# Sample rows of a trunk's GEMMs: unsplit fp32 on two column strips in place of two split terms

### What is the reference?

```python
def even_layer_prompt(x, g_mix, w_in, ...):      # and the same for the sample rows
    q, k, v, ga, u, vb, gb = split_even(rmsnorm(x, g_mix) @ w_in)
    ...
    return even_output(x, a, ga, bo, gb, w_out), ...

def odd_layer_sample(x, state, g_mix, w_in, w_out):
    q, k, v, g = split_ret(rmsnorm(x, g_mix) @ w_in, bsz, t)
    new_state, o = retention_chunk(state.astype(F32), q, k, v, retention_log_decay())
    return ret_output(x, o, g, w_out), new_state.astype(state.dtype)

def cross_attend(x, g, w_q, w_o, mem_k, mem_v):
    q = (rmsnorm(x, g) @ w_q).reshape(bsz, t, X_HEADS, X_HEAD_DIM)
    ...
    return x + o.astype(x.dtype) @ w_o
```

### What does the change do?

The sample rows are kept once, in fp32 (`xT_sample`, 64 columns per k). A group's sample block becomes two fp32 matmuls straight from `w_raw`: the first k on columns 0 to 63 of the array and rows 0 to 63 of the bank, the second k on 64 to 127. The two halves of the bank are still added by VectorE. The output projection of the cross attention keeps the split form with a tile of its own (`xT_sample_cross`). The splits of the sample rows on VectorE, and their copies on ScalarE where only the split needed them, go. Since TensorE now reads `w_raw`, the transfer into a slot waits for `w_used`, apart from the memory GEMMs and the slots that follow the cross output, where it waits for `lo_ready` as before.

```diff
-        xs = sb("xT_sample", [P, KT, 2 * NS], F32R)
+        xs = sb("xT_sample", [P, KT, NS])
+        xo = sb("xT_sample_cross", [P, XH, 2 * NS], F32R)
...
+            def last_read(L, g):
+
+                before = L.c + g - RING
+                cross_out = any(0 <= before - plan.groups[f"x{l}o"] < GPC for l in range(2))
+                return lo_ready if before < plan.groups["even"] or cross_out else w_used
+
             def group(L, g, w, k0, col, width=CW):
 
                 if not (L.k == 0 and L.c + g < RING):
-                    sp.wait_ge(lo_ready, L.at(g - RING + 1))
+                    sp.wait_ge(last_read(L, g), L.at(g - RING + 1))
...
             def chunk_a(L, h):
                 for g in range(GPC):
-                    sp.wait_ge(lo_ready, L.at(g - RING + 1))
+                    sp.wait_ge(last_read(L, g), L.at(g - RING + 1))
...
+            def sample_pair(slot, k, first, last, width=CW):
+
+                for kk in range(GK):
+                    strip = slice(NS * kk, NS * kk + NS)
+                    mm = pe.matmul(bank[NT][strip, 0:width], xs[:, k + kk, :], raw[:, slot, kk, 0:width], start=first, stop=last)
+                return mm
...
-                        for kk in range(GK):
+                        if t == NT and not cross_out:
+                            mm = sample_pair(slot, GK * order[g], g == 0, g == groups - 1, width)
+                        for kk in range(GK if t < NT or cross_out else 0):
...
                             else:
-                                pe.matmul(acc, xs[:, k, :], hi[:, kk, 0:width], start=first, stop=False)
-                                mm = pe.matmul(acc, xs[:, k, :], lo[:, kk, 0:width], start=False, stop=last)
+                                pe.matmul(acc, xo[:, k - k0, :], hi[:, kk, 0:width], start=first, stop=False)
+                                mm = pe.matmul(acc, xo[:, k - k0, :], lo[:, kk, 0:width], start=False, stop=last)
...
+                        if n == NT:
+                            mm = sample_pair(slot, GK * g, g == 0, g == GPC - 1)
+                        for kk in range(GK if n < NT else 0):
...
             def split_mix(half, g):
 
                 k = slice(GK * g, GK * g + GK)
                 act.wait_ge(mix_in[g], 32 * (half + 1))
-                copy(xl[:, k, :], xh[:, k, :].bitcast(F32))
-                copy(xs[:, k, 0:NS], xs[:, k, NS:2 * NS].bitcast(F32)).then_inc(mix_hi, 1)
+                copy(xl[:, k, :], xh[:, k, :].bitcast(F32)).then_inc(mix_hi, 1)
...
-            def lo_s(stage, c):
-                v.wait_ge(xt_hi_ready, plan.hi[stage, ("s", c)] + 1)
-                k = slice(4 * c, 4 * c + 4)
-                v.tensor_tensor(xs[:, k, NS:2 * NS], stgs[:, c], xs[:, k, 0:NS].bitcast(F32), ALU.subtract).then_inc(split_done, 1)
-
```

More of the change, by code:

```diff
@@ L268, in make_plan @@
     highs("n0", [(0, g) for g in range(GPC)] + late + [(1, GPC - 1), ("s", 3)])
-    splits("n0", [("s", c) for c in range(4)])
     weights("even", 11)
@@ L286, in make_plan @@
     xt("zt", order[4:])
-    highs("zt", order)
+    highs("zt", [n for n in order if isinstance(n, int)])
     weights("eout", 4)
@@ L294, in staged @@
         highs(st, [8, ("sp", 0), 9, ("sp", 1), ("s", 0), 10, ("sp", 2), 11, ("sp", 3), ("s", 1), ("s", 2)] + columns(3))
-        splits(st, [("sp", 0), ("sp", 1), ("s", 0), ("sp", 2), ("sp", 3), ("s", 1), ("s", 2), ("s", 3)])
+        splits(st, [("sp", g) for g in range(4)])
     staged("x0")
@@ L325, in make_plan @@
                 highs("n1", columns(n))
-                splits("n1", [("s", n)])
             weights("ret", 3 * RH)
@@ L625, in _, with gemm @@
         def _(pe):
-            def gemm(L, stage, tag, i=0, tiles=ALL, width=CW, groups=GPC, g0=0, between=None, parts=(xh, xl), order=range(GPC), k0=0):
+            def sample_pair(slot, k, first, last, width=CW):
[3 more added lines that the diff above has]
+                return mm
+            def gemm(L, stage, tag, i=0, tiles=ALL, width=CW, groups=GPC, g0=0, between=None, parts=(xh, xl), order=range(GPC), cross_out=False):
                 th, tl = parts
+                k0 = 12 if cross_out else 0
                 for g in range(groups):
@@ L665, in gemm_heads @@
                         head = slice(n * P, (n + 1) * P)
-                        for kk in range(GK):
+                        if n == NT:
+                            mm = sample_pair(slot, GK * g, g == 0, g == GPC - 1)
+                        for kk in range(GK if n < NT else 0):
                             k = GK * g + kk
                             first, last = g == 0 and kk == 0, g == GPC - 1 and kk == GK - 1
[L669 to L675, removed]
+                            pe.matmul(bank[n][:, :], hi[:, kk, head], xh[:, k, :], start=first, stop=False)
+                            pe.matmul(bank[n][:, :], hi[:, kk, head], xl[:, k, :], start=False, stop=False)
+                            mm = pe.matmul(bank[n][:, :], lo[:, kk, head], xh[:, k, :], start=False, stop=last)
                         if n == NT:
@@ L715, in xt_ready, with sample_ready @@
                     pe.wait_ge(*is_drained(stage, ("xt", name)))
+            def sample_ready(stage, c):
+                pe.wait_ge(xt_hi_ready, plan.hi[stage, ("s", c)] + 1)
             def split_ready(stage, name):
@@ L742, in first_use @@
                 elif n == NT and g % 2 == 0:
-                    split_ready(stage, ("s", g // 2))
+                    sample_ready(stage, g // 2)
             pe.wait_ge(consts_in, 16)
@@ L793, in n0_step @@
                 elif n == NT and g % 2 == 0:
-                    split_ready("n0", ("s", g // 2))
+                    sample_ready("n0", g // 2)
             base = plan.groups["even"]
@@ L1125, in first_columns @@
                                 else:
-                                    pe.matmul(bank[NT][:, :], xs[:, k, :], whi[:, g, kk, :], start=first, stop=False)
-                                    mm = pe.matmul(bank[NT][:, :], xs[:, k, :], wlo[:, g, kk, :], start=False, stop=last)
+                                    pe.matmul(bank[NT][:, :], xo[:, k - 12, :], whi[:, g, kk, :], start=first, stop=False)
+                                    mm = pe.matmul(bank[NT][:, :], xo[:, k - 12, :], wlo[:, g, kk, :], start=False, stop=last)
                             if t == NT:
@@ L1154, in cross @@
                 for n in range(1, 4 if l == 0 else 2):
-                    gemm(Lin(plan.groups[st + "o"]), st + "o", n, groups=2, g0=2 * n, k0=12,
+                    gemm(Lin(plan.groups[st + "o"]), st + "o", n, groups=2, g0=2 * n, cross_out=True,
                          between=lambda step: out_step(n, step))
@@ L1180, in last_columns @@
                                 else:
-                                    pe.matmul(acc[:, :], xs[:, k, :], hi[:, kk], start=first, stop=False)
-                                    mm = pe.matmul(acc[:, :], xs[:, k, :], lo[:, kk], start=False, stop=last)
+                                    pe.matmul(acc[:, :], xo[:, k - 12, :], hi[:, kk], start=first, stop=False)
+                                    mm = pe.matmul(acc[:, :], xo[:, k - 12, :], lo[:, kk], start=False, stop=last)
                         mm.then_inc(FULL("last", (t, n)), 1)
@@ L1358, in hi_s @@
                 act.wait_ge(*is_drained(stage, ("xt", ("s", c))))
-                copy(xs[:, 4 * c:4 * c + 4, 0:NS], stgs[:, c]).then_inc(xt_hi_ready, 1)
+                copy(xs[:, 4 * c:4 * c + 4], stgs[:, c]).then_inc(xt_hi_ready, 1)
             def column_his(stage, c, points, gains, steps, staged=False):
@@ L1393, in zt_hi @@
                 q = int(name[1])
-                copy(xs[:, 8 * q:8 * q + 8, 0:NS], bank_of("zt", ("xt", name))[:, :].rearrange("p (k n) -> p k n", n=NS)).then_inc(xt_hi_ready, 1)
+                copy(xs[:, 8 * q:8 * q + 8], bank_of("zt", ("xt", name))[:, :].rearrange("p (k n) -> p k n", n=NS)).then_inc(FREE("zt", ("xt", name)), 1)
             def rstd(n):
@@ L1813, in cross @@
                 act.wait_ge(*is_full(st, "oS"))
-                copy(xs[:, 12:16, 0:NS], bank_of(st, "oS")[:, 0:XH * NS].rearrange("p (h n) -> p h n", n=NS)).then_inc(xt_hi_ready, 1)
+                copy(xo[:, :, 0:NS], bank_of(st, "oS")[:, 0:XH * NS].rearrange("p (h n) -> p h n", n=NS)).then_inc(xt_hi_ready, 1)
                 if l == 1:
@@ L1921, in load_mix @@
                 act.dma_start(xh[:, k, :].bitcast(F32), src[:, :, 0:SEQ]).then_inc(mix_in[g], 16)
-                act.dma_start(xs[:, k, NS:2 * NS].bitcast(F32), src[:, :, SEQ:SEQ + NS]).then_inc(mix_in[g], 16)
+                act.dma_start(xs[:, k], src[:, :, SEQ:SEQ + NS]).then_inc(mix_in[g], 16)
             def split_mix(half, g):
@@ L2071, in third_columns @@
                 split_lo(stage, 1)
-                lo_s(stage, 0)
                 lo_k(stage, 10, gains)
@@ L2076, in third_columns @@
                 split_lo(stage, 3)
-                lo_s(stage, 1)
                 stage_s(stage, 2, gains)
```

(14 more changed lines are left out.)

### What did one profiled run look like?

The page is one execution under the profiler, slowest core; times in us unless marked ns, Lnnn a source line. Parts: engine busy times, 40 slices in busy tenths (PEclk is TensorE's granted clock), DMA queues, the critical chain, the costliest instruction groups (busy, mean ns, idle before and its releaser), DMA issues.

```text
span 3215.4 us, 41279 instructions
## 1 busy us (share of the span) xinstructions
PE 3166.4 (98%) x14931; PEld 2499.1 (78%) x14931; DVE 1022.2 (32%) x1787; ACT 994.3 (31%) x1515; POOL 1057.1 (33%) x444
## 2 busy tenths in 40 slices
PE   8999999999999999999999999999999999999997
PEld 6887777778888787777868777786877778888876
DVE  2202253323113523324142332414233350130337
ACT  6523343333323431222213122221312231122343
POOL 6633323222333233332323233232323323333321
PEclk9999999999999999999999999999999999999999
DMA  7433222223223343334334333434433373332233
GB/s 268 142 86 96 74 67 72 61 74 125 79 79 112 119 168 118 106 114 141 117 131 128 119 112 108 143 115 135 128 121 113 114 241 100 101 121 79 79 125 124
DMA packets 211009, 374.26 MB, mean 116 GB/s; under 512 B 20401, under 2 KB 59281, under 8 KB 207569
## 3 DMA queue, kind: packets, MB, share of 16 engines
q1 hardware_dynamic: 137744, 233.34, 23.4%
q10 hardware_dynamic: 73104, 138.57, 12.8%
HBM read 312.68 MB, written 60.16 MB: 116 GB/s over the span
## 4 chain that ended last, share of the span: by engine, by line
PE 94%; DVE 4%; ACT 1%; issue 1%; DVEq 0%; DMA 0%; ACTq 0%
PE bank L644 22%; PE bank L646 22%; PE bank L645 22%; PE bank L648 5%; PE bank L649 5%; PE bank L686 4%; PE bank L1254 2%; PE bank L1250 1%; PE bank L1216 1%; PE bank L1207 1%; PE bank L670 1%; PE bank L672 1%; PE bank L671 1%; PE bank L1246 1%; PE bank L903 1%
## 5 line engine op out<-in xcount | busy, mean ns | idle before, releaser
L621 POOL TENSOR_TENSOR w_lo<-w_raw,w_hi 128x1024 fp32r<-128x1024 f32 x440 | 1056.9, 2403 | 2117.1 <-ACT w_hi L1321 2116.5
L644 PE MATMUL bank<-w_hi,xT_hi 128*128 128x512 f32 (+1 forms) x2688 | 1096.4, 408 | 2.8 <-ACT R L1333 2.3
L646 PE MATMUL bank<-w_hi,xT_lo 128*128 128x512 f32 (+1 forms) x2688 | 1045.4, 389 | 0.0
L645 PE MATMUL bank<-w_lo,xT_hi 128*128 128x512 f32 (+1 forms) x2688 | 1042.1, 388 | 0.0
L1321 ACT ACTIVATE w_hi<-w_raw 128x1024 fp32r<-128x1024 f32 x440 | 466.2, 1060 | 1367.2 <-PE bank L649 1254.0
L644 PEld LDWEIGHTS bank<-w_hi,xT_hi 128*128 128x128 f32 x2688 | 506.0, 188 | 135.5 <-issue 41.0
L645 PEld LDWEIGHTS bank<-w_lo,xT_hi 128*128 128x128 f32 x2688 | 506.4, 188 | 106.4 <-issue 13.4
L646 PEld LDWEIGHTS bank<-w_hi,xT_lo 128*128 128x128 f32 x2688 | 505.1, 188 | 107.7
L648 PE MATMUL bank<-w_hi,xT_sample 128*128 128x512 f32 (+1 forms) x768 | 309.5, 403 | 0.0
L649 PE MATMUL bank<-w_lo,xT_sample 128*128 128x512 f32 (+1 forms) x768 | 297.6, 388 | 0.0
L1333 ACT ACTIVATE R<-bank 128x512 f32<-128x512 f32 (+5 forms) x230 | 115.0, 505 | 350.3 <-PE bank L686 280.0
(11 more groups left out here) (226 smaller groups left out, 2482.6 us busy)
## 6 DMA issues: line engine op xcount, KB each, us to landing
w_raw<-in_w_in_ret SPq DMA_DIRECT2D x128, 512.0 KB, 3.7
w_raw<-in_w_in_even SPq DMA_DIRECT2D x80, 512.0 KB, 3.6
w_raw<-in_w_in_ret SPq DMA_DIRECT2D x128, 256.0 KB, 3.0
R<-in_state_ret ACTq DMA_DIRECT2D x64, 512.0 KB, 5.2
out_ret_state_sample<-R ACTq DMA_DIRECT2D x64, 512.0 KB, 3.4
w_raw<-in_w_out_ret SPq DMA_DIRECT2D x64, 512.0 KB, 3.6
w_raw<-in_w_out_even SPq DMA_DIRECT2D x32, 512.0 KB, 3.6
mix_scratch<-R ACTq DMA_DIRECT2D x16, 576.0 KB, 3.3
```

What stands on the lines that cost most here:

```text
L621: pool.tensor_tensor(wlo[:, s], raw[:, s], whi[:, s].bitcast(F32), ALU.subtract).then_inc(lo_ready, 1)
L644: pe.matmul(acc, th[:, k, tok], hi[:, kk, 0:width], start=first, stop=False)
L645: pe.matmul(acc, th[:, k, tok], lo[:, kk, 0:width], start=False, stop=False)
L646: mm = pe.matmul(acc, tl[:, k, tok], hi[:, kk, 0:width], start=False, stop=last)
```

### How long did it take before?

| what | value |
|---|---|
| time, median of 3 runs | 3217.06 us (3215.24 to 3220.32) |
| profiled execution: time, span | 3217.2 us, 3215.4 us |
| granted TensorE clock | 0.996 |
| PE busy | 3166.4 us, 98% |
| PEld / DVE / ACT / POOL busy | 78% / 32% / 31% / 33% |
| chain that ended last | PE 94%, DVE 4%, ACT 1%, issue 1% |
| DMA | 374.26 MB, mean 116 GB/s |

### Did it help?

The kernel now needs 7.5% more time.

The changed kernel takes 3458.35 us (median of 4 runs, 3455.5 to 3461.08) against 3216.15 us: ratio 1.0749, 95% interval 1.0737 to 1.0762, 242 us slower.

The account below looks back on a forecast made before the run. The prediction took TensorE, busy 98% of the span, to set the end. From 3217 us it took 170 us for cheaper sample blocks and added 25 us for ScalarE's later steps: 3072 us, range 3035 to 3125.

Parts of the forecast that it names:

- The price of the pair: Sample block of each weight group on TensorE: two strip matmuls in about 0.48 us against 0.92, saving 170 us in all.
- The strips run side by side: Sample block on TensorE: matmuls on separate column strips overlap, read from sixteen on four strips in 1.93 us together.
- the strongest way to slower: Sample block: two 64-column strips run in turn, 0.96 us against 0.92, ScalarE's lag costs 40 us: about 3270 us; slower 0.05.
- The weights are not late: Weight slots: landing, w_hi and w_lo take 7.2 us, against three groups of some 6 us each before next use.
- ScalarE's lag: ScalarE's in-order queue: waiting for the landing delays evictions and exponentials up to 3.7 us; some TensorE users wait, 25 us.

### Why was the prediction wrong?

A gain of 145 us was forecast, to 3072 us; the kernel became 242 us slower. The main causes are two, and each was sized by a run. Of the 386 us by which the forecast missed, the pair's price makes up about 270 (100 us lost where 170 were to be won) and the lag of ScalarE about 116 (141 us where 25 were forecast). The late transfers, through ScalarE's order, cost about 140 us: with them in place but ScalarE's cast moved one group later the kernel took 3319.6 us in place of 3458.4, and with the pair kept but the transfers as before it took 3317.0 us. The pair on strips costs the other 100 us: 3317.0 against 3216.5 us.

**The price of the pair: the step that failed.** A pair of strip matmuls was to cost 0.48 us. That was read from an earlier strip group of the trace of before, sixteen rows on four strips of 32 columns in 1.93 us. The prediction took the sixteen rows for sixteen matmuls, so 0.48 us for four. But the program issues eight there (two k, four states); each fp32 matmul is two rows, two passes of 0.43 us. Four strips side by side take twice what was read, 0.96 us, and a pair on two strips has 0.86 us of data before anything else. Against four split matmuls at 0.23 us, 0.905 us together, no more than 0.05 us per group was ever to be had, 18 us in all, not 170.

**What the pair costs beyond its data.** It took 1.21 us, 0.35 us more than its two passes. That comes with the change from all columns to strips and back, not with the type: with one fp32 matmul on all 128 columns, the same two passes, the block cost 0.867 us. Ahead of the strips and behind them the weight loads do not run under the neighbours. The same cost stood in the trace of before, around the strips of 32 from which the price was read (matmuls, then weight loads with the idle time before them in brackets):

```profile
1249.81 0.40 PE L646 MATMUL bank<-w_hi,xT_lo 128*128 128x512 f32 x1
...
1251.99 0.50 PE L1216 MATMUL bank<-ret_split 128*128 128x512 f32 x1
1252.33 0.39 PE L644 MATMUL bank<-w_hi,xT_hi 128*128 128x512 f32 x1
...
1250.14 0.16 PEld L1207 LDWEIGHTS bank<-R 128*32 128x32 f32 x8 [0.36 <-issue]
...
1251.99 0.19 PEld L1216 LDWEIGHTS bank<-ret_split 128*128 128x128 f32 x1 [0.84 <-issue]
```

From L646 to L644 it is 2.52 us; less twice 0.23 us the strip group cost 2.06 us, four passes of 0.43 us and 0.34 us more. So the extra cost comes once per block of strips, about as much for sixteen rows as for four, and these rows showed it before the change. The Trainium skill says of it (TensorEngine Tiling (Array Packing), Key Properties): "Changing tiling mode (not just tile) drains the TensorE". The traces agree, with 0.81 us without a weight load behind a pair and 1.21 us against 0.867 us.

**The strips run side by side.** Right: the strongest way to slower was said to be strips that run one after the other, put at 0.96 us by the same count of rows. Counted rightly that would be 4 times 0.43 = 1.72 us of data; the pair took 1.21 us. The slowdown came by other ways.

**The weights are not late.** Right: with the late transfers, and `w_hi` and `w_lo` made a whole group later in ScalarE's order, the kernel took 3319.6 us, as with the pair alone (3317.0).

**ScalarE's lag: the mechanism was right, the size was off by more than five.** The prediction saw that ScalarE would wait for the landing in its order, and gave the delays that follow on TensorE 25 us, an estimate with no row behind its size. The lag measured 141 us in the changed kernel (3458.4 less 3317.0) and 160 us with the late transfers alone in the kernel before (3376.2 less 3216.5). Two parts make it up, read from the spans and PE's busy times with the late transfers and with the pair alone: TensorE without work 94 us more (138 against 44 us), and 49 us more of busy PE (3321.0 against 3271.8 us) at a mean granted clock of 0.983 against 0.997.

For the first part, the prediction put the readers of a late eviction four blocks of 1.4 us behind. In the program the two that waited most stand closer: attention's product with the values (L919, 22.0 us in all) two blocks behind the transposition that ScalarE evicts for it, the retention scores (L1249, 28.0 us) three blocks, and four only for the sample rows. Three blocks are some 4.1 us (18 matmuls at 0.23), but in one such place of the retention stage it took 5.5 us from the freed slot to the end of the eviction: 3.72 us of landing, then `w_hi`, then the eviction itself. For the second part the prediction had no term. In the stretches at the lower clock, 1.2 GHz, PE was busy 92 us in the changed kernel and 7 us with the pair alone; half of the difference, 43 us, is an estimate of the clock's share in the 49.

### What carries over to other kernels?

Before a matmul is priced from a trace, count its rows against the loop that issues it: an fp32 matmul is two rows here. Measure a block of strips from the full matmul ahead of it to the second one behind it: here each block lost some 0.35 us beyond its passes, with two of them or with four, so strips want long runs, not one pair between full matmuls. When a buffer is to be freed later, ask which in-order engine waits for its refill and what stands behind it there: moving that wait one group on gave back 139 us without another byte of buffer. And a new wait on TensorE can be dearer than its length: behind some of them, though not all, the granted clock fell to its lower level.

### What did the runs show of the hardware that was not expected?

Rows of strips interleave: of a pair the first passes of both strips start 6 to 7 ns apart, and the second passes 0.48 us after the first, again 6 to 7 ns apart. An fp32 pass of 512 columns takes 0.43 us, a split one in fp32r 0.23 us, so an fp32 matmul costs 0.86 us where a two-term split costs 0.46 us. Going from all columns to strips and back cost 0.34 to 0.35 us, whether the strips between ran two passes or four.
